# Gates summed on VectorE and written by copying indirect DMAs; the modulation's products moved to the first projection on GpSimd

**Profiler page.** The page is one execution under the profiler, slowest core; times in us unless marked ns, Lnnn a source line. Parts: engine busy times, 40 slices in busy tenths (PEclk is TensorE's granted clock), DMA queues, the critical chain, the costliest instruction groups (busy, mean ns, idle before and its releaser), DMA issues. The chain is left out here.

```text
span 2800.5 us, 33723 instructions
## 1 busy us (share of the span) xinstructions
PE 2130.9 (76%) x12868; PEld 1876.0 (67%) x12868; DVE 1510.0 (54%) x2248; ACT 1215.6 (43%) x1708; POOL 1036.2 (37%) x590
## 2 busy tenths in 40 slices
PE   5979799995000099997876775745899999999992
PEld 5957689995000099875654775644788888888882
DVE  3432288742000055665554626755677777777775
ACT  3321254542000044445554462121577777777772
POOL 0000268888888700024441000200244444444440
PEclk9957899998555599999898896976999999999996
DMA  6551346675222256767774330020577777777774
GB/s 223 189 216 60 130 150 179 179 186 106 0 0 0 21 198 212 230 221 251 264 242 179 134 107 0 1 77 31 217 279 273 274 267 275 288 275 267 259 275 157
DMA packets 132791, 482.61 MB, mean 172 GB/s; under 512 B 52544, under 2 KB 52880, under 8 KB 95376
## 3 DMA queue, kind: packets, MB, share of 16 engines
q1 hardware_dynamic: 73984, 419.46, 42.7%
q0 software_dynamic: 53536, 42.15, 7.5%
q10 hardware_dynamic: 5104, 18.78, 1.8%
HBM read 453.90 MB, written 51.58 MB: 180 GB/s over the span
## 5 line engine op out<-in xcount | busy, mean ns | idle before, releaser
L914 PE MATMUL ps<-wr,hgr 128*128 128x512 f32 x1536 | 392.6, 413 | 361.7 <-DVE hgr L997 361.7
L914 PEld LDWEIGHTS ps<-wr,hgr 128*128 128x128 f32 x1536 | 299.5, 198 | 444.1 <-DVE wr L891 372.9
L1025 POOL DMA_INDIRECT shares<-big x256 | 475.7, 1858 | 80.9 <-issue 77.7
L891 DVE TENSOR_TENSOR wr<-big,wr 128x1024 fp32r<-128x1024 f32 x248 | 332.3, 1340 | 302.8 <-ACT wr L884 301.3
L907 PEld LDWEIGHTS ps<-htr,wr 128*128 128x128 f32 x3072 | 374.6, 192 | 7.9 <-DVE wr L891 2.8
L907 PE MATMUL ps<-htr,wr 128*128 128x256 f32 x3072 | 376.5, 284 | 3.7 <-DVE wr L891 2.4
L2108 POOL TENSOR_SCALAR pr<-big 128x128 fp32r<-128x128 f32 x128 | 262.5, 2056 | 187.3 <-issue 167.6
L1950 DVE TENSOR_TENSOR wr<-big,wr 128x1024 fp32r<-128x1024 f32 x220 | 264.5, 1234 | 86.3 <-ACT wr L1944 86.3
L884 ACT ACTIVATE wr<-big 128x1024 fp32r<-128x1024 f32 x256 | 266.3, 1054 | 77.5 <-DMA big<-in_peer 76.5
L1962 PE MATMUL ps<-pr,htr 128*128 128x128 f32 x2048 | 243.1, 277 | 3.9 <-POOL pr L2108 3.9
L1962 PEld LDWEIGHTS ps<-pr,htr 128*128 128x128 f32 x2048 | 235.6, 193 | 4.8 <-POOL pr L2108 4.7
(11 more groups left out here) (368 smaller groups left out, 2849.9 us busy)
## 6 DMA issues: line engine op xcount, KB each, us to landing
big<-in_peer SPq DMA_DIRECT2D x128, 1024.0 KB
big<-in_wgu SPq DMA_DIRECT2D x128, 1024.0 KB
big<-in_wd SPq DMA_DIRECT2D x64, 1024.0 KB
big<-in_w_in SPq DMA_DIRECT2D x33, 1024.0 KB
big<-in_w_ada SPq DMA_DIRECT2D x24, 1024.0 KB
shares<-big POOLq DMA_DIRECT2D x16, 1024.0 KB, 20.7
big<-shares POOLq DMA_DIRECT2D x64, 256.0 KB, 6.5
big<-in_w_out SPq DMA_DIRECT2D x8, 1024.0 KB
```

The lines of the kernel that those rows point to most:

```text
L891: V.step(V.e.tensor_tensor(pair_of(q)[:, 1, :], raw_of(q), pair_of(q)[:, 0, :].bitcast(F32), ALU.subtract), "p lo")
L914: inst = T.e.matmul(bank(2 * t_ + c), HGR[:, i % 2, x, t_ * 128:(t_ + 1) * 128], w[:, y, c * 512:(c + 1) * 512], start=i == 0 and p_ == 0, ...
L1025: G.e.indirect_dma_start(shares, bass.IndirectOffsetOnAxis(ap=EIX[:, g, k:k + 1], axis=0), GV_[:, g, k:k + 1], None, compute_op=ALU.add).t ...
```

**Starting point.**

- runs: 2806.15, 2811.95, 2811.0 us; median 2811.0
- the profiled execution: 2802.4 us, of which span 2800.5
- TensorE busy, mean granted clock: 2130.9 us (76%), 0.873
- VectorE, ScalarE, GpSimd busy: 1510.0, 1215.6, 1036.2 us
- DMA: 482.61 MB, mean 172 GB/s
- largest line on GpSimd: L1025, 256 indirect DMAs, 475.7 us

**Task.**

```python
def peer(xn, w_q, sub_keys, u, v):                # 8 heads, 128 keys per half, top 16
    q = (xt @ w_q).reshape(t, 8, 2, 128)
    sc = jnp.einsum("thpc,hpnc->thpn", q, sub_keys)
    top_s, top_i = lax.top_k(sc, 16)
    cand_s = top_s[:, :, 0, :, None] + top_s[:, :, 1, None, :]       # 16 x 16 pairs
    cand_i = top_i[:, :, 0, :, None] * 128 + top_i[:, :, 1, None, :]
    best_s, best_pos = lax.top_k(cand_s.reshape(t, 8, 256), 16)
    idx = take_along_axis(cand_i, best_pos)       # 16 of 16384 experts per head
    gate = softmax(best_s)
    act = einsum("cd,ced->ce", x, u[idx]);  hid = gelu(act) * gate
    out = einsum("ce,ced->cd", hid, v[idx])       # over 8 heads x 16 experts

def second_block(x, c, w_ada, b_ada, ...):
    mod = silu(c) @ w_ada + b_ada                 # 1024 -> 6144, one row for all tokens
    sh1, sc1, g1, sh2, sc2, g2 = split(mod, 6)
    h = rms_norm(x, norm1_w) * (1 + sc1) + sh1
    ...                                           # mixer, then a 64-expert layer
```

**Change tried.**

- `zero_G` becomes `ada_G`: from the start GpSimd loads the 24 `w_ada` blocks itself into three buffers, multiplies each by SiLU(c) and adds it to `MOD0` (two instructions of 128x2048 each), and clears `shares` in between. The first 14 blocks lie in memory that `rope_V` uses after, the others in memory (`pre`) of the projection's split halves, so that load 14 waits for the last projection and `rope_V` waits for 14 blocks.
- SiLU(c) moves from `keys_A` to `first_A`. `attend_T` does the 12 summing matmuls at steps 18 to 29 and ScalarE copies the result's first row out; it is stored in `modrow` and sent back to 128 partitions by `peer_G` at m = 30. ScalarE's and GpSimd's work for `w_ada` in the `v` steps goes, as do its ring slots.
- `gates_V` now sums equal experts of a token over the heads so far: for column r, one instruction with `accum_out` over the first n columns, into `GSUM`. Of a token's equal experts the last column holds the full sum, so a copy in the order of the heads is enough. `peer_G` writes with copying indirect DMAs, group by group (first the token halves of heads 0 to 3, then of 4 to 7), and waits for the half's DMAs each 16 columns.
- One group is chosen ahead of the steps, not two, and its gates too. In `peer_V` each piece of the rest has a price, and a step spends 1.5 of it; `EXP_AT` becomes {1, 21, 48, 72}.

```diff
-        ada = [(k, j) for k in range(8) for j in range(3)]
...
-                if 31 + (4 * n) // 3 == m:
-                    unit(("w_ada", n), I["w_ada"][ada[n][0], ada[n][1]], ("mod part", n + 1))
...
         def first_A(A):
...
+            A.wait_ge("vec", 16)
+            A.step(A.e.activation(CA_, vec("c"), ACT.Silu), "c act")
...
         def rope_V(V):
+            V.wait_ge("mod part", ADA_EARLY)
...
+        ADA_EARLY, MOD_FROM = 14, 18
...
         def attend_T(T):
+                n = i - MOD_FROM
+                if 0 <= n < 12:
+                    T.wait_ge("mod part", 24)
+                    T.wait_ge("mod", n) if n else None
+                    T.wait_ge("yt", turned_before(i))
+                    T.step(T.e.matmul(bank(5), ones, MOD0[:, n * 512:(n + 1) * 512], start=True, stop=True), "mod mm")
...
+        def ada_G(G):
+            def load(n):
+                k, j = ada[n]
+                dst = ABUF[n % 3] if n < ADA_EARLY else BBUF[n % 3]
+                G.e.dma_start(dst, I["w_ada"][k, j]).then_inc(s(f"ada {n % 3}"), 16)
+            for n in range(3):
+                load(n)
+            G.step(G.e.memset(MOD0, 0.0))
...
+            for n in range(24):
...
+                G.wait_ge(f"ada {n % 3}", 16 * (n // 3 + 1))
+                G.step(G.e.tensor_tensor(w, w, bc(CA_[:, k:k + 1], [P, 2048]), ALU.mult))
+                G.last()
+                G.step(G.e.tensor_tensor(o, o, w, ALU.add), "mod part")
+                if n < 16:
+                    G.e.dma_start(shares.rearrange("(n p w) o -> n p (w o)", n=16, p=P)[n], ZERO
+                                  ).then_inc(s("zeroed"), 16)
+                if n + 3 < 24:
+                    if n + 3 >= ADA_EARLY:
+                        G.wait_ge("lin mm", 17)
+                    G.last()
+                    load(n + 3)
...
-        EXP_AT = {2: 0, 9: 1, 54: 2, 55: 3}
+        EXP_AT = {1: 0, 21: 1, 48: 2, 72: 3}
+        READY = {g: i + 1 for i, g in EXP_AT.items()}
...
         def gates_V(V, g):
...
+            for r in range(64 * q + (0 if q else 16), 64 * q + 64):
+                if r % 4 == 0 and r - 5 in steps:
+                    V.wait_ge(*steps[r - 5])
+                n = r // 16 * 16 + 16
+                V.step(V.e.scalar_tensor_tensor(out=JUNK[:, r % 8, 0:n], in0=EF[:, t_, 0:n], scalar=EF[:, t_, r:r + 1],
+                                                in1=GV_[:, t_, 0:n], op0=ALU.is_equal, op1=ALU.mult,
+                                                accum_out=GSUM[:, t_, r:r + 1]), "gates" if r % 64 == 63 else None)
...
+                if r % 4 == 3:
+                    yield 0.65 if q else 0.45
...
         def peer_T(T):
-            T.wait_ge("mod part", 24)
-            for j in range(12):
...
-                T.step(T.e.matmul(bank(4 + j % 4), ones, MOD[:, j * 512:(j + 1) * 512], start=True, stop=True), "mod mm")
...
         def peer_V(V):
+                if stopped and q >= READY[stopped]:
+                    stopped = 0
+                if q + 2 >= POOLED and not stopped:
+                    credit = min(credit + 1.5, 3.0)
+                    while credit > 0 and not stopped:
...
         def peer_G(G):
-                        for k in range(16 * h, 16 * h + 16):
-                            G.e.indirect_dma_start(shares, bass.IndirectOffsetOnAxis(ap=EIX[:, g, k:k + 1], axis=0),
-                                                   GV_[:, g, k:k + 1], None,
-                                                   compute_op=ALU.add).then_inc(s(f"scatter share {t_}"), 16)
+            for g in range(4):
+                q, t_ = g // 2, g % 2
+                G.wait_ge("gates", g + 1)
+                for k in range(64 * q, 64 * q + 64):
+                    if k and k % 16 == 0:
+                        G.wait_ge(f"scatter share {t_}", 16 * k)
+                    G.e.indirect_dma_start(shares, bass.IndirectOffsetOnAxis(ap=EIX[:, t_, k:k + 1], axis=0),
+                                           GSUM[:, t_, k:k + 1], None).then_inc(s(f"scatter share {t_}"), 16)
...
                 if m == 30:
                     G.wait_ge("hid lo", 56)
+                    G.wait_ge("mod stored", 16)
+                    G.e.dma_start(MOD, bc(modrow, [P, 6144])).then_inc(s("mod back"), 16)
```

216 lines of the change are left out of this document (116 added, 100 removed).

**Estimate beforehand.** GpSimd's queue of 256 adding DMAs was taken to bound the kernel, leaving TensorE a 303 us hole. First stage +99.5, scatter -155, `v` steps -85, tail -8, modulation's return +8 gave -140.5: 2670 us as a median, range 2590 to 2765.

**Effect.** Change in run time: -3.8%.

| | before | after |
|---|---|---|
| median | 2811.5 us | 2703.2 us (2698.4 to 2708.9) |
| ratio | 1 | 0.962 (0.959 to 0.964) |
| span of the profiled execution | 2800.5 us | 2707.1 us |

The change makes the kernel 3.8% faster: 108 us, where 141 were forecast. The time lies inside the range and inside the likeliest case's own (2620 to 2730), but 33 us above where that case stood (2670), and near the lower end of rival 2's (2695 to 2755). The profiled execution of after is the slowest of its four, that of before the fastest of its own, so the profiles differ by 93.4 us.

The account below looks back on a forecast made before the run.

Parts of the forecast that it names:

- the likeliest case: Whole kernel: 2670 us as a median, own range 2620 to 2730, chance 0.50.
- rival 2: First stage: each VectorE split waits for its own GpSimd instruction, and the clock falls with gaps: 2695 to 2755 us, chance 0.13.
- The scatter: GpSimd's 256 indirect DMAs copy at 1.04 us instead of adding at 1.555; TensorE's hole 145 us instead of 303: gain 155.
- Rival 1: Scatter: the copy costs what the addition costs, the 155 us gain becomes a loss of 15: 2840 us, slower, chance 0.12.
- The `u` steps: Before TensorE's hole: gate sums and underpriced pieces of choosing on VectorE make some steps late, +3 us in all.
- The `v` steps, the tail: Without the modulation 67 steps run at 2.80 us, -85; sending its row back costs +8; the 12 closing matmuls go, -8.
- The projections: First stage, 17 units of 5.76 us: a unit's two splits wait once for GpSimd, +4 us (0 to 43).
- The wait on 14 blocks: First stage, before the rotary work: VectorE waits for GpSimd's added weight blocks, 10.4 done when needed, +31 us (15 to 45).
- The rotary part: First stage, before attention's first matmul: about 8 GpSimd instructions of 3.81 us hold VectorE, +30 us (0 to 46).
- The start: First stage: ScalarE waits for `vecs` until about 18.9 us, loads share the DMA engines, scalings meet GpSimd: +15 us.
- Attention: First stage: 12 more matmuls, 10.48 us at full clock, run at half clock: +21 us (10 to 21).
- The sign: Whole kernel gets faster: chance 0.86 of faster by more than 5.6 us, 0.02 within that, 0.12 slower.

Follow-up runs that it names:

- the dearer prices: Kernel with the modulation in TensorE's hole, four gate sums priced 0.75 and 1.0 instead of 0.45 and 0.65, no credit saved at stops: 2556.5 us against 2557.8.

**Why the prediction was right, and where not.**

**The scatter (155 forecast, 171.6 measured).** The step was right in kind: the row of L2119, not the adding DMA's 144 packets, gave the price. The issue takes 0.959 us, nearer to that row's least (957 ns) than to its median (1036), which I took; beside the `u` steps it takes 1.43 with the gap instead of 1.6 (173 issued by 841 us, where 157 were forecast, and eight waits of 23 us in all, where six of 12 were), and the hole is 117 us, not 145. Rival 1 was right in its size too: with adding DMAs the kernel is 171 us slower, where 170 were named, and loses, at 2874 us against 2840, on a first stage 56 us dearer than forecast. What I drew from the rule in the Trainium skill, "DMA: Bandwidth & Descriptors", section "SWDGE vs HWDGE vs iDMA" (one descriptor pair for each DMA operation, so an equal price), had a premise that isn't so: the copying DMA has 32 packets and not 144. Nor do packets set the price: L2119 has 144 and takes 957 ns at least, the copying L1100 has 32 and takes 959, and the adding one has 144 and takes 1551, for the same 256 lists. Why adding is dearer stays open.

**The `u` steps (+3 forecast, +14.7 measured).** The sums themselves were issued as forecast, every 0.17 to 0.24 us, but their prices and the first group were mis-sized. Four sums priced 0.45 and 0.65 take 0.7 to 1.0 us, and 9 of the 11 late splits stand beside such runs of sums. A stop left its step's credit unspent, so that the first step behind it did 20 sums in a row (617.9 to 621.6), 3.7 us where 1.65 were free. And the first group's sums took 17.8 us (551.0 to 568.8), not 8.6: GpSimd makes the low parts of the first 8 steps at that time, and four of the sums waited 2.4 us each for one. Neither the +3 nor the +14.7 is paid in full, as the dearer prices showed: the scatter's queue runs from the first sums to the hole's end and absorbs most or all of it. The late first group, 9 us, moves the start of that queue; that it costs as much was not tried.

**The `v` steps, the tail (-77 and -8 forecast, -80.0 and -8.5 measured)** were right. `MOD`'s way back costs 4 us of the 8 that I took (the 67 steps take 191.6 us, where 67 at 2.80 are 187.6; TensorE waits 2.4 at 1226).

**The projections (+4 forecast, +38.8 measured)** are the step that failed: "A unit's two splits are issued so, and wait once". I let decide that a split already issued behind another goes first, against the earlier trace rows. In the earlier trace rows it does: GpSimd's instruction there takes 0.59 us at least, and 2.37 in that row, since it waited both for the split that ran when it began and for the next one.

```profile
L2108 POOL TENSOR_SCALAR pr<-big x128: 591/1967/2369, 1968.0 to 2718.1; 128x128 fp32r<-128x128 f32 x128
```

In the projections it does not: the second split is issued at 89.10, before the multiplication starts at 89.17, and still waits for it, so that a pair takes 9.73 us. GpSimd's instruction in the earlier trace rows has a scalar in place of the second tensor and 128 columns in place of 2048; the earlier trace rows had two tensors on both sides and the right answer. Which of the two, form or size, decides who goes next was not tried, and stays open. That the scalar form held VectorE as well in the experiment with it, at 2048 columns and for a part of its length, speaks against the form as the whole reason. So rival 2's first sentence happened (each split waits for its own GpSimd instruction, +43 named), with its price. Its second came in part, without a price: the granted clock was 0.86 from 53 to 150 us (1.00 before), but a unit's matmuls then take 8.4 and 6.0 us by turns, and its splits 10.3.

**The wait on 14 blocks (+31 forecast, +18.2 measured)** was about right by accident. I had GpSimd at 10.4 blocks when the projections end. It had done 12 long before, since the projections took 39 us longer, and what the rotary part waited for was two blocks queued behind a load that waits for the projections. The diff shows that wait, and the change's section had it; I didn't follow it as an engine's queue.

**The rotary part (+30 forecast, +46.6 measured)**: the mechanism was right, the count too low. I counted 8 holds of 3.81 us; 14 of VectorE's instructions were held, by 3.3 us each on average, among them two copies of 64 columns. The Trainium skill, "GPSIMD Engine Reference", section "Elementwise — side-by-side cycle accounting", has 4497 ns for such an addition. The trace agrees for the first 14 of the 24 blocks (4.50 us at 196.98, 5.4 to 5.5 where a split ran at its start), while the other 10 take 3.81 to 4.28, from 3.81 as in before.

**The start (+15, +19.8)**: `vecs` landed not at 18.9 but at 27.2 us. I had put the three loads' delay on x and the constants, and not on `vecs`; without them it lands at 18.8.

**Attention (+21 forecast, +32.3 measured)**: of this 24.5 us are the matmuls (2.04 each; at half clock 1.75 was forecast from the tail's 0.87), and 7.9 the idle time right ahead of them, 0.45 to 0.88 at each, which I left out: each waits until ScalarE has copied out the row of the one before (that copy ends at 331.17, and the next matmul starts at 331.27).

**The sign** came from two large terms, the scatter and the `v` steps, that were right within 17 us. The 47 us between the forecast and the profile are 56 of the first stage and 11 of everything after, less 20 that the other terms gave more.

**What to carry to other kernels.**

A step that is moved under another engine's idle time is free only if it shares nothing with the engine that sets the pace there: GpSimd was idle in the first stage, but its two-input instructions held VectorE's one for one, and the move cost 155 us to save 89. Look first for a stretch in which the pacing engine itself stands still, as here TensorE's hole, where TensorE made the same sums, still waited 34 us for the scatter, and the kernel came to 2558 us. And when two rows disagree on who waits for whom, trust the one in which both instructions have the form and the size of the case at hand, and give the other a price and a chance.
